# A fused two-block diffusion network: the second block's context is turned and normed early, and its columns are multiplied beside the two latent norms

## The diff under test

The context is loaded in the stage of the first block's second norm, with the router's small loads ahead of their stage; TensorE turns it after the sums, and ScalarE copies it out of PSUM before it shifts the latents. Its squares (GpSimd), their sums and the root come in the router's stage, the reciprocal and the gain in the ranks' stage. It is scaled (VectorE) and shifted (ScalarE) within the last eight experts, for which ScalarE's loop is now written out. The two norms of the latents share one stage, each over 256 columns, in which TensorE computes six of the context's tiles of x, B and C between and after the two sums; GpSimd clears the padded buffers there and copies the normed context beside the latents for the joint tiles. The tiles of the first two weight blocks are computed apart for context ("c") and latents ("l"), 256 columns each; those of the next two blocks together ("b", 512), and the last block is latents alone, as before. The time-step products and the convolutions move back accordingly.

```diff
...
+        def loads(block):
+            @block.sync
+            def _(sp):
+                for i in range(2):
+                    sp.dma_start(xin[:, i, :], d["ctx_2"][0, i * P:(i + 1) * P, :]).then_inc(xl, 16)
+                sp.dma_start(wr[:, :, 0:N_GRP], d["w_group"].rearrange("(k p) n -> p k n", p=P)).then_inc(loaded, 16)
+                sp.dma_start(wr[:, :, N_GRP:n], d["w_router"].rearrange("(k p) n -> p k n", p=P)).then_inc(loaded, 16)
+                sp.dma_start(br[:, 0:N_GRP], d["b_group"].partition_broadcast(P)).then_inc(loaded, 16)
+                sp.dma_start(br[:, N_GRP:n], d["b_router"].partition_broadcast(P)).then_inc(loaded, 16)
+                sp.dma_start(iota, d["k_iota"][:, 0:CAP]).then_inc(loaded, 16)
+
...
+        def turn_context(pe):
+            pe.wait_ge(xl, 32)
+            for k in range(KT):
+                for i in range(2):
+                    ins = pe.transpose(ps[:, 4 + k // 2, k % 2 * CTX + i * P:k % 2 * CTX + (i + 1) * P], xin[:, i, k * P:(k + 1) * P], self.ident)
+                ins.then_inc(c2turned, 1)
...
+        def keep_context(act):
+            for b in range(4):
+                act.wait_ge(c2turned, 2 * b + 2)
+                act.activation(c2raw[:, 2 * b:2 * b + 2, :], ps[:, 4 + b, :].rearrange("p (k t) -> p k t", k=2), ACT.Copy)
...
         lg, e, e2, pri = A.take(2, n), A.take(2, N_EXP), A.take(2, N_EXP), A.take(2, N_EXP)
         oh1, oh2, comb = A.take(2, N_EXP), A.take(2, N_EXP), self.wgt
...
+            def _(pool):
+                pool.memset(eps, EPS).then_inc(eps_set, 1)
+                for k in range(KT):
+                    pool.tensor_tensor(c2sq[:, k, :], c2raw[:, k, :], c2raw[:, k, :], ALU.mult).then_inc(c2squared, 1)
...
                     ins.then_inc(hturned, 1)
+                for k in range(KT):
+                    pe.wait_ge(c2squared, k + 1)
+                    ins = pe.matmul(ps[:, 3, 0:CTX], self.ones, c2sq[:, k, :], start=k == 0, stop=k == KT - 1)
+                ins.then_inc(c2summed, 1)
...
+                act.wait_ge(c2summed, 1)
+                act.wait_ge(eps_set, 1)
+                act.activation(self.c2rstd, ps[:, 3, 0:CTX], ACT.Sqrt, scale=1.0 / D, bias=eps)
...
                 dve.tensor_scalar(chosen2, chosen, -1e4, 1e4, ALU.mult, ALU.add).then_inc(rk, 1)
+                dve.reciprocal(self.c2rstd, self.c2rstd)
+                self.gain(dve, self.gain2, self.mod2, "mix_pre")
...
+                    def shift(k):
+                        act.wait_ge(c2scaled, k + 1)
+                        act.activation(self.c2h[:, k, :], self.c2h[:, k, :], ACT.Identity, bias=self.mod2[:, k, 1:2])
+                    with act.Fori(0, turns * per_turn) as it:
                         gates(it, 1)
                         keep_down(it, 0)
                         silu(it, 1)
+                    for e in range(turns * per_turn, last):
+                        gates(0, e + 1)
+                        if e > turns * per_turn:
+                            shift(e - 1 - turns * per_turn)
+                        keep_down(0, e)
+                        silu(0, e + 1)
                     keep_down(0, last)
+                    for k in range(last - 1 - turns * per_turn, KT):
+                        shift(k)
 
...
+                    def scale(k):
+                        dve.scalar_tensor_tensor(self.c2h[:, k, :], self.c2raw[:, k, :], self.gain2[:, k, 1:2], self.c2rstd,
+                                                 ALU.mult, ALU.mult).then_inc(c2scaled, 1)
...
                         step(0, e)
+                        scale(e - turns * per_turn)
+                    for k in range(last - turns * per_turn, KT):
+                        scale(k)
                     for o in range(KT):
...
-        def copy_latent(act, k):
-            act.activation(raw[:, k, CTX:TOK], self.xT[:, k, :], ACT.Copy)
-        self.norm_modulate("final", self.xT, self.xT, self.P_("final"), None, None, A,
-                           pe_after=turn_context, dve_after=keep_context, act_each=copy_latent)
+        self.moe1_again, self.moe1_rounds = again, rounds
...
-        def scaling(dve):
-            for k in range(KT):
-                for v, (a, b) in enumerate(((CTX, TOK), (0, CTX))):
-                    dve.scalar_tensor_tensor(hT[:, k, a:b], raw[:, k, a:b], self.gain2[:, k, v:v + 1], rstd[:, a:b],
-                                             ALU.mult, ALU.mult).then_inc(scaled, 1)
-
-        def shifting(act):
-            for k in range(KT):
-                for v, (a, b) in enumerate(((CTX, TOK), (0, CTX))):
-                    act.wait_ge(scaled, 2 * k + v + 1)
-                    act.activation(hT[:, k, a:b], hT[:, k, a:b], ACT.Identity, bias=self.mod2[:, k, v:v + 1])
-        self.rms("mix_pre", raw, KT, TOK, rstd, sq, after=scaling, act_after=shifting)
...
+        seq = [("c", t) for t in range(8)] + [("l", t) for t in range(8)] + [("b", t) for t in range(8, 16)] + \
+              [("l", t) for t in range(16, 20)]
+        cols = {"c": lambda k: c2h[:, k, :], "l": lambda k: hT[:, k, CTX:TOK], "b": lambda k: hT[:, k, :]}
+        ahead = 6
+        held = []
...
+        def tile(pe, n, w):
...
+            if n >= NBANK:
+                pe.wait_ge(freed, n - NBANK + 1)
+            for k in range(KT):
+                ins = pe.matmul(ps[:, n % NBANK, 0:TOK if kind == "b" else SEQ], w[:, k, t % 4 * P:(t % 4 + 1) * P], cols[kind](k),
+                                start=k == 0, stop=k == KT - 1)
+            ins.then_inc(made, 1)
...
+                ring.send(sp, self.ends["experts1"] + 3)
                 sp.dma_start(wdt, d["w_in_2"].rearrange("(k p) n -> p k n", p=P)[:, :, O_DT:O_DT + 48]).then_inc(small, 16)
...
+                pool.memset(rawl, 0.0)
+                for k in range(KT):
+                    pool.tensor_copy(hT[:, k, 0:CTX], c2h[:, k, :])
 
...
             def _(pe):
-                n = self.products(pe, [self.feature_tiles(hT, 0, TOK)], made, freed)
-                pe.wait_ge(small, 48)
-                for c in range(NC):
+                def sums(i):
                     for k in range(KT):
...
-                        ins = pe.matmul(ps[:, 7, c * 48:(c + 1) * 48], hT[:, k, c * P:(c + 1) * P], wdt[:, k, :],
-                                        start=k == 0, stop=k == KT - 1)
...
+                        ins = pe.matmul(ps[:, 6 + i, 0:SEQ], self.ones, sq[:, k, :], start=k == 0, stop=k == KT - 1)
+                    ins.then_inc(summed, 1)
+                sums(0)
+                for n in range(ahead):
+                    if n == 2:
+                        sums(1)
+                    if n % 4 == 0:
+                        held.append(ring.take(pe))
+                    tile(pe, n, held[-1][0])
+
...
+                def keep(n):
+                    act.wait_ge(made, n + 1)
+                    act.activation(rawc[:, seq[n][1], 1:1 + CTX], ps[:, n % NBANK, 0:CTX], ACT.Copy).then_inc(freed, 1)
+                for i in range(2):
+                    for k in range(KT):
+                        if i == 1:
+                            act.wait_ge(scaled, k + 1)
+                        act.activation(sq[:, k, :], self.xT[:, k, :], ACT.Square).then_inc(squared, 1)
+                    act.wait_ge(meaned, i + 1)
+                    act.activation(rstd[i], rstd[i], ACT.Sqrt).then_inc(rooted, 1)
+                for k in range(KT):
+                    act.wait_ge(scaled, KT + k + 1)
+                    act.activation(lat_h[:, k, :], lat_h[:, k, :], ACT.Identity, bias=self.mod2[:, k, 0:1])
+                act.wait_ge(zeroed, 1)
+                for n in range(ahead):
+                    keep(n)
+
...
+                for i in range(2):
+                    dve.wait_ge(summed, i + 1)
+                    dve.tensor_scalar(rstd[i], ps[:, 6 + i, 0:SEQ], 1.0 / D, EPS, ALU.mult, ALU.add).then_inc(meaned, 1)
+                    dve.wait_ge(rooted, i + 1)
+                    dve.reciprocal(rstd[i], rstd[i]).then_inc(inverted, 1)
+                    dve.wait_ge(inverted, i + 1)
+                    for k in range(KT):
+                        g = self.P_("final")[:, k:k + 1] if i == 0 else self.gain2[:, k, 0:1]
+                        if i == 1:
+                            dve.wait_ge(scaled, k + 1)
+                        dve.scalar_tensor_tensor((self.xT, lat_h)[i][:, k, :], self.xT[:, k, :], g, rstd[i], ALU.mult,
+                                                 ALU.mult).then_inc(scaled, 1)
...
+                for n in range(ahead, 8):
+                    tile(pe, n, held[1][0])
+                for n in range(8, 16):
+                    w, used = held[(n - 8) // 4]
+                    tile(pe, n, w)
+                    if n % 4 == 3:
+                        pe.drain().then_inc(used, 1)
+                for n in range(16, 28):
...
+                        pe.wait_ge(small, 48)
+                        pe.wait_ge(freed, 16)
+                        for c in range(NC):
```

(116 more changed lines are left out.)

5 lines of the change are left out of this document (removed).

## What the kernel has to compute

```python
def first_block(...):
    ...
    h2 = rms_norm(x, norm2_g[l]) * (1.0 + sc2) + sh2
    x = x + g2 * hier_moe(h2, ...)            # 32 experts, top 2
    ...
    return rms_norm(x, final_norm_g)

def modulate(x, gain, shift, scale):
    return rms_norm_2(x, gain) * (1 + scale) + shift

def token_mixer_2(h, n_rows, h0_f, h0_b, w_in, ...):
    proj = h @ w_in
    u_f, z, xbc, dt_raw, gate_logits = jnp.split(proj, [i1, i2, i3, i4], axis=-1)
    ...
    xbc = jax.nn.silu(centred_dwconv(xbc, conv_w, conv_b, n_rows))
    ...

# second_block, DEPTH = 1: the context first, then the latents from its final state
mix_c, hf_c, hb_c = token_mixer_2(modulate(hc, norm_mix_pre[l], csh1, csc1), 1, h0, h0, *mix_w)
mix_x, _, _ = token_mixer_2(modulate(hx, norm_mix_pre[l], sh1, sc1), rows, hf_c, hb_c, *mix_w)
```

## Baseline

| | |
|---|---|
| time, median of 3 runs | 2438.97 us (2432.44 to 2440.29) |
| the profiled execution: its time, its span | 2439.99 us, 2438.2 us |
| TensorE busy | 2105.0 us (86%) |
| VectorE, ScalarE, GpSimd busy | 814.2, 356.8, 127.7 us (33, 15, 5%) |
| HBM read over the span | 561.62 MB, 231 GB/s |
| granted TensorE clock, mean | 0.914 of full |

### Its profile

One profiled execution on the slowest core, in us unless ns is written; L12 is line 12 of the kernel. 1 busy time (PEld: TensorE's weight loads), 2 busy tenths in 40 slices (PEclk: granted clock), 3 DMA queues, 4 the chain that ended last, 5 costly groups with the idle time before them and its releaser, 6 DMA issues. The chain is left out here.

```text
span 2438.2 us, 26705 instructions
## 1 busy us (share of the span) xinstructions
PE 2105.0 (86%) x10920; PEld 1368.5 (56%) x10920; DVE 814.2 (33%) x1730; ACT 356.8 (15%) x595; POOL 127.7 (5%) x184
## 2 busy tenths in 40 slices
PE   6988998995899968888888679779999699888885
PEld 3477467643788854555455344556888654444543
DVE  4267168286643121111111224666111222111102
ACT  1123123001210021111111211102110211000001
POOL 0004004100000000000000010014000000000000
PEclk9999999996999979999999889989999779888888
DMA  8240340321175439999999811200434579999994
GB/s 313 104 173 3 114 173 1 113 104 69 55 287 210 144 137 429 429 430 430 430 430 429 349 39 55 84 0 12 141 118 155 221 324 429 428 428 428 428 428 179
DMA packets 112075, 564.15 MB, mean 231 GB/s; under 512 B 11037, under 2 KB 17889, under 8 KB 86885
## 3 DMA queue, kind: packets, MB, share of 16 engines
q1 hardware_dynamic: 111566, 562.56, 57.1%
q10 hardware_dynamic: 407, 0.13, 0.0%
HBM read 561.62 MB, written 1.05 MB: 231 GB/s over the span
## 5 line engine op out<-in xcount | busy, mean ns | idle before, releaser
L652 PE MATMUL ps<-arena 128*128 128x256 f32 (+1 forms) x2880 | 823.8, 447 | 42.5 <-PEq L336 15.4
L652 PEld LDWEIGHTS ps<-arena 128*128 128x128 f32 x2880 | 551.7, 193 | 305.4 <-issue 244.2
L2519 PE MATMUL ps<-arena 128*32 128x512 f32 x1024 | 138.2, 662 | 32.6 <-DMA arena<-in_w_e_up 28.5
L1700 PE MATMUL ps<-arena 128*32 128x512 f32 x1024 | 124.5, 602 | 9.2 <-issue 9.0
L1742 PE MATMUL ps<-arena 128*128 128x256 f32 x512 | 129.5, 409 | 0.7 <-ACT arena L1790 0.7
L592 DVE SCALAR_TENSOR_TENSOR arena<-arena 128x512 f32<-128x512 f32 x168 | 123.8, 751 | 4.6
L1742 PEld LDWEIGHTS ps<-arena 128*128 128x128 f32 x512 | 102.8, 206 | 16.6 <-ACT arena L1790 1.6
L2519 PEld LDWEIGHTS ps<-arena 128*32 128x32 f32 x1024 | 29.1, 115 | 120.1 <-issue 86.8
L1733 PE MATMUL ps<-arena 128*32 128x512 f32 x512 | 68.2, 603 | 31.9 <-ACT arena L1790 22.6
L2585 PE MATMUL ps<-arena 128*128 128x256 f32 x256 | 82.0, 490 | 0.7 <-ACT arena L2644 0.7
L2575 PE MATMUL ps<-arena 128*32 128x512 f32 x512 | 67.1, 637 | 14.3 <-DMA arena<-in_w_e_down 7.2
(11 more groups left out here) (404 smaller groups left out, 2324.4 us busy)
## 6 DMA issues: line engine op xcount, KB each, us to landing
arena<-in_w_gate SPq DMA_DIRECT2D x34, 2048.0 KB, 25.0
arena<-in_w_in SPq DMA_DIRECT2D x33, 2048.0 KB, 7.7
arena<-in_w_up SPq DMA_DIRECT2D x33, 2048.0 KB, 27.0
arena<-in_w_down SPq DMA_DIRECT2D x32, 2048.0 KB, 22.7
arena<-in_w_e_gate SPq DMA_DIRECT2D x32, 2048.0 KB, 29.2
arena<-in_w_e_up SPq DMA_DIRECT2D x32, 2048.0 KB, 25.3
arena<-in_w_e_down SPq DMA_DIRECT2D x32, 2048.0 KB, 32.4
arena<-in_w_ada SPq DMA_DIRECT2D x12, 2048.0 KB, 9.0
```

The costliest lines, as they stand in the source:

```text
L652: ins = pe.matmul(self.ps[:, n % NBANK, 0:cols], lhsT(w, k), rhs(w, k), start=k == 0, stop=k == kt - 1)
L1700: ins = pe.matmul(ps[q * CAP:(q + 1) * CAP, bank, :], x[:, 2 * q + i, :], mat(b, w)[:, 2 * q + i, :], start=i == 0, stop=i == 1, skip_grou ...
L2519: ins = pe.matmul(ps[q * CAP:(q + 1) * CAP, n, :], xe[e // pair % 2][:, 4 * h + q, e % pair * CAP:(e % pair + 1) * CAP], mat(b)[:, q, n * ...
```

## Timing with the edit

The kernel now needs 1.4% less time.

The change made the kernel faster: 2404.07 us (median of 4 runs, 2398.86 to 2408.55) against 2438.87 for the kernel before on the same chip, a ratio of 0.986 with a 95% interval of 0.9845 to 0.9874. That is 34.8 us.

The account below looks back on a forecast made before the run. The prediction took a starved TensorE as the bound behind the experts. Its terms, from first sums to last four tiles, summed to 146 us against 176.3, so 30 saved: 2439 less 30 is 2409 us, range 2400 to 2420.

Parts of the forecast that it names:

- TensorE is the bound, but starved: From first sums of squares to last x, B, C product: TensorE idles for two chained norms, waking twice at half rate.
- DMA is nearly silent there: In that same stretch behind the experts, DMA was said to move almost nothing, so weights are not the limit.
- two context tiles 7.0: Right after the first sums of squares, TensorE would compute two 256-column context tiles in 7.0 us.
- The first sums: First norm's sums of squares on TensorE, at the start of the stretch: 5.9 us, the pace of before.
- The eight joint tiles: The x, B, C tiles computed for context and latents together, ahead of the time-step products: 55.4 us.
- Those products: The time-step products, after the eight joint tiles and before the last four tiles: 9.4 us.
- Splitting eight tiles: Computing eight x, B, C tiles at 256 columns instead of 512 would cost about 1.5 us in all.
- The context's loading, turning and norming in the first block: Work moved to the first block and its expert loop: costs and savings called zero overall.
- The late context: In the first block's norm, ScalarE copies the turned context before its shift: some 2 us if it lands late.
- the router's loads, issued earlier: In the first block, TensorE's wait on these loads, part of 11.58 us idle, shrinks by about 2.
- The tail: After the products, VectorE's convolutions follow them as before, so this part keeps its length.
- The strongest case for slower: TensorE stays at half rate through all sixteen narrow tiles, adding 56 us, giving 2465 us; chance of slower 0.03.

## Afterwards

### Why the prediction was right

The likeliest time was 2409 us, 30 saved, with a range of 2400 to 2420, and 2404.07 was measured. Of the 34.8 us saved, 32.2 lie in the stretch from the first residual add behind the experts to the end of the last x, B, C product: it took 188.8 us before and takes 156.6 after. They have three parts, none of which the prediction priced by itself. The other 2.6 us lie outside the stretch, where executions of the same code scatter by more.

**The main cause is that the two latent norms hold up TensorE for less time: 25.2 us of the stretch.** Their chain became shorter (the first part), and products of the context run beside it (the second). Which of the two is worth more isn't shown: it is 14.0 against 11.2 us in the stretches and 11.8 against 12.2 in the times, and the four traces that part them run from 164.5 to 170.6 us.

- **The shorter chain of norms: 14.0 us.** Taking the context out of the two latent norms, which then share one stage of 256 columns, shortened the stretch from 181.8 us (the old kernel with only its sends moved beside the norm) to a mean of 167.8 (four traces of the changed kernel with no product beside the norms). The way from the first square of the norms to the first product fell from 37.4 us to between 18.9 and 24.3. In times the step is from 2428.06 to about 2416 us.
- **Products beside the norms: 11.2 us.** With six context tiles beside the norms the stretch is 156.6 (one trace). The tiles themselves are 21 us of work, but without them the norms leave TensorE idle for only 3.7 to 3.9 us between the two sums and 6.9 behind them, and with them it is still idle for 5.0 (4.27 waiting for the first weights, 0.73 at the barrier): 5.6 us less. Another 4.1 us are in the sums themselves, which take 7.3 us together against a mean of 11.5 in the four traces. The second sums took 3.62 us with tiles right ahead of them (in the changed kernel, and again with its sends put back into a stage of their own) and 4.17 to 6.59 behind idle time. The first took 3.72 us against 3.72 to 6.66 behind the same idle time, and there the one trace of the changed kernel was lucky in its clock. The remaining 1.5 us lie in the products behind the norms. In times the step is from about 2416 to 2404 us.
- **Sends out of the barrier: 7.0 us**, 188.8 to 181.8 in the stretch; the kernel before with this alone took 2428.06 against 2436.98 us.

The parts were measured one after the other, so they belong to this order: with the sends put back into a stage of their own, the changed kernel lost only 3.4 us of stretch (159.9 against 156.6). The 14 us include the joining of the two norm stages; the context's leaving and that joining were not run apart.

Point by point:

- "TensorE is the bound, but starved" behind the experts: right; it was idle between the sums and woke at a low clock, three times rather than the two it names (a grant of 0.62 from 1385 to 1391 us, 0.53 from 1400 to 1407, 0.50 from 1423 to 1427). "DMA is nearly silent there": wrong for the beginning. Before, the first three weight blocks were still landing at 408 GB/s from 1385 to 1391 us and at a mean of 261 from there to 1400; that they had been sent ahead of the norms was overlooked, and with it the third part.
- The forecast added up 146 us from the first sums to the last product; it measured 150.9 (1370.33 to 1521.18). **The step that failed is the tile term behind the first sums, "two context tiles 7.0".** They took 4.27 us of waiting for the first weights and then 8.88, so 6.1 more than that term. The sends had moved into the norms' stage, and the first block landed at 1378.3, behind the sums, which ended at 1374.1.
- The same oversight on the other side: the forecast counted from the first sums in both kernels, as though the way from the experts to them stayed. It fell from 12.0 to 5.2 us, because the norms no longer wait behind the barrier of the sends. The kernel before with just that moved began its norm 4.6 us after the add. These two misses, 6.1 lost and 6.8 won, nearly cancel; that the total came out so close to the forecast is luck.
- The first sums, put at 5.9 us, took 3.72, at a full clock where it was 0.62 before. The eight joint tiles, put at 55.4, took 58.4 (13.81 from 1440.69, then 44.55 from 1462.31); 2.7 of the 3.0 us more fell on the two tiles behind the narrow time-step products, at a grant of 0.50 in their first 5 us. Those products took 8.0 instead of 9.4. The narrow tiles held to the estimate: ten in 35.16 us, four in 14.03 and 14.05. Splitting eight tiles, put at about 1.5 us, is 0.8 by the prediction's own terms (56.2 less 55.4).
- The context's loading, turning and norming in the first block, called zero: right in sum (36.3 us before and 36.5 after, from that norm's first square to the first send of the experts' weights), but only because two misses cancel. The late context cost 5.5 us, not 2, and the router's loads, issued earlier, gave back 4.7, not 2.
- The tail was said to stay, and did: the convolutions follow the products as before. From the last product to the next stage's first matmul it was 21.8 us before (1561.26 to 1583.08) and 22.4 after (1521.18 to 1543.63).
- The strongest case for slower, the half rate through all sixteen narrow tiles for 56 us: it did not come. The grant was 1.00 from 1405 to 1440, in which ten of them ran, and in the four before; it was low only for the first two, behind the wait for weights.

### What to carry to other kernels

Before pricing what two engines can do side by side, price the idle gaps that the shortened chain would leave: here 21 us of products found only 10.6 us of idle time and filled 5.6 of it, and the shorter chain by itself was worth about as much as they were. Look for stages in which only the queue's engine works: its sends hold everyone at the barrier (7.0 us here), and moving them beside computation pays, until the first consumer of those sends stands idle for them instead (4.27 us here). When a change takes work out of a stage, list everything that stage did, the transfers too.

### What was not expected of the hardware

Three sends of 2 MB each took SyncE 4.4 to 6.0 us from the start of the first to the end of the last in eight traces, the third of them 3.4 to 5.0 us by itself; that was long enough to set the length of a stage with nothing else in it. The granted clock of the changed kernel was 0.50 over the 5 us right behind 64 instructions of 48 columns, although TensorE had been busy for all of them (8.00 of 8.00 us), and the 512-column tile behind them took 9.8 us (1462.31 to its copy at 1472.15) against 6.9. This is no accident of one execution: in all eight traces the grant was 0.68 to 0.92 over these 64 instructions and 0.50 to 0.58 over the 3 to 5 us behind them; why is not shown. And the same sixteen summing instructions behind the same 3.15 us of idle time took from 3.72 to 6.66 us in five traces of three kernels.
